# Expert lookup of a hybrid decoder step: the next tile's projections at three matmuls to a pair of calls, with the lookup's steps laid out anew

**Profile.** How to read it: one execution, slowest core, us unless ns; L and a number is a source line. 1 busy time by engine, 2 the same in 40 slices (tenths; PEclk the granted TensorE clock), 3 DMA queues, 4 the chain that set the end, 5 groups by cost and what they waited for, 6 DMA issues and landing times. The chain is left out here.

```text
span 3960.8 us, 33923 instructions
## 1 busy us (share of the span) xinstructions
PE 2314.9 (58%) x9722; PEld 797.2 (20%) x9722; DVE 2290.5 (58%) x5501; ACT 1128.1 (28%) x3649; POOL 1274.0 (32%) x1247
## 2 busy tenths in 40 slices
PE   7999826965564563464456456346445645534587
PEld 3555413433110110020011011002001101100133
DVE  4235134627487568558658756855965874685322
ACT  3222104411223223322322322332232232222233
POOL 0000021300444344344434434434443443444100
PEclk9899957988675675675567567568556756755799
DMA  2201137960999999999999999999999999999711
GB/s 98 87 28 54 35 128 251 348 236 14 399 417 421 400 410 421 421 385 421 422 395 422 422 405 412 421 421 394 421 421 395 422 421 391 409 421 421 272 54 46
DMA packets 216893, 1265.70 MB, mean 320 GB/s; under 512 B 27493, under 2 KB 30394, under 8 KB 81330
## 3 DMA queue, kind: packets, MB, share of 16 engines
q0 software_dynamic: 165008, 1147.82, 70.5%
q1 hardware_dynamic: 44410, 98.60, 7.3%
q10 hardware_dynamic: 7296, 17.21, 1.2%
HBM read 1241.58 MB, written 26.47 MB: 320 GB/s over the span
## 5 line engine op out<-in xcount | busy, mean ns | idle before, releaser
L2232 DVE CUSTOM_DVE_ANT_0 ex_ring<-ex_ring,ex_rows 128x1024 f32<-128x1024 f32 x1056 | 1290.9, 1223 | 877.1 <-DMA ex_ring<-in_expert_uv,ex_idx_cur 865.8
L2149 POOL DMA_INDIRECT ex_ring<-in_expert_uv,ex_idx_cur x1056 | 1164.0, 1102 | 1691.3 <-PE ex_acc L2271 1375.9
L2271 PE MATMUL ex_acc<-ex_ring,ex_diag 128*32 128x512 f32 x4224 | 888.5, 914 | 1192.2 <-ACT ex_diag L2187 1161.0
L2178 ACT ACTIVATE ex_act_out<-ex_dots 128x2 f32<-128x2 f32 x528 | 107.2, 203 | 1783.9 <-DVE ex_dots L2232 1783.6
L2271 PEld LDWEIGHTS ex_acc<-ex_ring,ex_diag 128*32 128x32 f32 x4224 | 108.7, 130 | 1919.0 <-ACT ex_diag L2187 1757.7
L1880 PE MATMUL ex_pk<-ex_w,ex_aT 128*128 128x512 f32 x576 | 280.7, 631 | 57.2 <-DVE ex_aT L1928 57.2
L2187 ACT ACTIVATE ex_diag<-ex_pick_row,ex_coef 128x32 f32<-128x32 f32 x1056 | 282.2, 314 | 49.3 <-ACT ex_coef L2181 0.8
L2181 ACT ACTIVATE ex_coef<-ex_act_out,ex_gate_cur 128x1 f32<-128x1 f32 x1056 | 253.3, 287 | 17.4
L293 PE MATMUL pj_bank<-pj_aT,pj_wbuf 128*128 128x512 f32 x512 | 224.7, 594 | 0.4 <-ACT pj_aT L408 0.4
L1861 PE MATMUL ex_pt<-ex_wo,ex_aT 128*128 128x512 f32 x288 | 153.5, 684 | 46.3 <-DVE ex_aT L1928 38.8
L2409 PE MATMUL fi_pg<-fi_wg,fi_aT 128*128 128x512 f32 x288 | 140.7, 646 | 32.5 <-PEq L76 32.5
(11 more groups left out here) (352 smaller groups left out, 2476.7 us busy)
## 6 DMA issues: line engine op xcount, KB each, us to landing
ex_ring<-in_expert_uv,ex_idx_cur POOLq DMA_INDIRECT x1056
at_ring<-in_cache_kT POOLq DMA_DIRECT2D x64, 256.0 KB, 6.3
at_ring<-in_cache_kT SPq DMA_DIRECT2D x64, 256.0 KB, 8.0
at_ring<-in_cache_v SPq DMA_DIRECT2D x64, 256.0 KB, 7.8
at_ring<-in_cache_v POOLq DMA_DIRECT2D x64, 256.0 KB, 6.3
pj_wbuf<-in_w_in SPq DMA_DIRECT2D x6, 2048.0 KB, 9.2
ex_ring<-in_w_queryT ACTq DMA_DIRECT2D x4, 2048.0 KB, 23.3
fi_x<-mid_h SPq DMA_DIRECT2D x10, 512.0 KB, 3.6
```

The costliest lines, as they stand in the source:

```text
L2149: pool.indirect_dma_start(ring[:, c % RING, :], None, t["expert_uv"], bass.IndirectOffsetOnAxis(idx_cur[k % 2][:, i:i + 1], 0)).then_inc(c ...
L2178: act.activation(act_out[:, half, :], dots[:, half, :], ACT.Gelu).then_inc(gelu_done, 1)
L2232: dve.tensor_tensor_reduce(out=u, in0=u, in1=rows[:, j, :], scale=1.0, scalar=0.0, op0=ALU.mult, op1=ALU.add, accum_out=dots[:, q % HALVES ...
L2271: mm = pe.matmul(acc[n][quarter(j), :], diag[:, q % HALVES, p, :], ring[:, c % RING, D + n * 512:D + (n + 1) * 512], start=False, stop=las ...
```

**Starting point.**

| what | value |
|---|---|
| time of the profiled execution | 3962.55 us |
| span of its profile | 3960.8 us |
| mean granted TensorE clock | 0.705 |
| busy: PE, DVE, ACT, POOL | 2314.9, 2290.5, 1128.1, 1274.0 us |
| gather issues (L2149) | 1056, from 984.5 to 3698.5 us |
| DMA rate in most slices of the gather | 421 or 422 GB/s |
| DMA rate in its lower slices | 385 to 412 GB/s |
| L2232, VectorE waiting for gathered rows | 865.8 us in all |
| L2149, POOL waiting for TensorE to free slots | 1375.9 us in all |
| L1880 scores | 576 matmuls, 280.7 us busy |
| L1861 output projection | 288 matmuls, 153.5 us busy |

**Task.**

```python
D_MODEL, N_KEYS, N_EXPERTS, PEER_HEADS, PEER_TOPK = 1024, 128, 128 * 128, 8, 16
h = h + jnp.concatenate([y_ssm, y_diff], axis=-1) @ w_out
m = rmsnorm(h, g_ffn)
h = h + peer(m, w_query, sub_keys, expert_u, expert_v)

def one(xt):                                   # 128 tokens
    q = (xt @ w_query).reshape(blk, PEER_HEADS, 2, D_KEY // 2)
    s = jnp.einsum('thcd,cnd->thcn', q, sub_keys)
    s1, i1 = lax.top_k(s[:, :, 0], PEER_TOPK)
    s2, i2 = lax.top_k(s[:, :, 1], PEER_TOPK)
    cand = (s1[..., :, None] + s2[..., None, :]).reshape(blk, PEER_HEADS, 256)
    cidx = (i1[..., :, None] * N_KEYS + i2[..., None, :]).reshape(blk, PEER_HEADS, 256)
    sc, pos = lax.top_k(cand, PEER_TOPK)
    idx = jnp.take_along_axis(cidx, pos, axis=-1)
    g = jax.nn.softmax(sc, axis=-1)
    act = jax.nn.gelu(jnp.einsum('thkd,td->thk', expert_u[idx], xt), approximate=False)
    return jnp.einsum('thk,thkd->td', g * act, expert_v[idx])
```

**Patch.** The side of TensorE yields after two matmuls and after one by turns (ten steps for the 16 matmuls of the projection, twenty for the 32 of the scores) instead of after every two (eight and sixteen). Nearly all pauses of the three sides get new lengths. Counted from 1, the steps in which things happen are these:

| step of | before | after |
|---|---|---|
| TensorE: first transposes | 9 | 5 |
| TensorE: projection | 13 to 20 | 13 to 22 |
| TensorE: second transposes | 30 | 41 |
| TensorE: scores | 34 to 49 | 49 to 68 |
| TensorE: rows copied | 104 | 117 |
| ScalarE: first copy, square, second copy | 11, 26, 33 | 9, 31, 43 |
| ScalarE: exponentials, gates from | 97, 103 | 114, 120 |
| VectorE: first copy, the two adds to h1 | 17, 25, 29 | 11, 25, 29 |
| VectorE: norm, second copy | 33, 37 | 39, 47 |
| VectorE: searches | 44 to 95 | 61 to 112 |
| VectorE: indices, division | 96 to 103, 104 | 113 to 120, 121 |

For the first tile ScalarE takes 36 steps, not 27, before the folding. VectorE takes 33 as before, and its norm is now step 39.

```diff
@@ front_tensor
-            yield from pause(8)
+            yield from pause(4)
             pe.wait_ge(x_in, 32 * (k + 1) + (16 * (REP - 1) if k == LAST else 0))
             turn()
-            yield from pause(4)
+            yield from pause(8)
             pe.wait_ge(taken_a, 2 * k + 1)
             pe.wait_ge(taken_v, 2 * k + 1)
...
                     if c == KT - 1:
                         mm.then_inc(projected, 1)
-                    if c % 2:
+                    if c % 3:
                         yield
             if k == 0:
                 fold_queries(pe)
-            yield from pause(9)
+            yield from pause(18)
             pe.wait_ge(m_ready, k + 1)
             turn()
-            yield from pause(4)
+            yield from pause(8)
...
                     if c == KT - 1:
                         mm.then_inc(scored, 1)
-                    if c % 2:
+                    if c % 3:
                         yield
-            yield from pause(54)
+            yield from pause(48)
             pe.wait_ge(ranked, PAIRS * (k + 1))
             copy_rows(pe, k, (0, 1))
@@ front_scalar
-            yield from pause(10)
+            yield from pause(8)
             take(2 * k + 1)
-            yield from pause(15)
+            yield from pause(22)
             act.wait_ge(h1_ready, 2 * (k + 1))
...
-            yield from pause(7)
+            yield from pause(12)
             take(2 * k + 2)
-            yield from pause(64)
+            yield from pause(71)
             act.wait_ge(ranked, PAIRS * (k + 1))
@@ front_vector
-            yield from pause(16)
+            yield from pause(10)
             take(2 * k + 1)
-            yield from pause(8)
+            yield from pause(14)
             for n in range(2):
...
                 yield from pause(4)
+            yield from pause(6)
             dve.wait_ge(rooted, k + 1)
...
-            yield from pause(4)
+            yield from pause(8)
             take(2 * k + 2)
-            yield from pause(7)
+            yield from pause(14)
             for n in range(PAIRS):
                 yield from search(dve, k, n, v)
@@ experts, ScalarE's program
-                for _ in range(27):
+                for _ in range(36):
                     next(first)
```

**Forecast.** The kernel was taken to be bound by the gather, at 421 GB/s in most slices. Nine tenths of some 53 us lost beside the projections, less 2, gave 46 us gained: 3916 us, range 3898 to 3942.

**Effect.** New time over old: 0.9959, so close to no change.

The changed kernel takes 3944.61 us (median of 7 runs, 3942.08 to 3951.06), the kernel before 3962.13 us (median of 7, 3956.4 to 3966.31). The ratio is 0.9959, 95% interval 0.9948 to 0.9971: faster by some 17 us, where 46 were forecast.

A forecast was written before the change was run, and what follows sets the result against it.

The forecast's parts named there:

- Some 53 us hang on the dips beside the projections: Gather beside each tile's projection: 242, 360 and 381 GB/s against 421 lose 6.7 us per tile, some 53 us over eight tiles.
- Nine tenths of these 53 us arrive in the time: Whole kernel: nine tenths of the 53 us lost beside the projections, less 2 us, are gained, 46 us.
- The cause is steps that meet too early.: Front of each tile: TensorE and ScalarE wait 4.9, 7.2 and 6.9 us for VectorE, holding back the ring.
- On the first tile the norm, now behind the folding of the query weights, costs 1 to 2 us.: First tile: VectorE now normalizes after the folding, costing 1 to 2 us once.
- A wait for the load of h1, which now comes sooner before its use, may cost 1 us or so a tile.: First transposes, moved to pair 2: only 6 us after h1's load was issued, not 20; 1 us or so a tile.
- The strongest way to the slower side: Tile fronts: late loads stall TensorE over 10 us, clock stays half, about 3985 us; slower by over 0.2% given 0.04.

**Why the prediction was wrong: the dips went as forecast, but half of what they had cost came back in other calls, mostly beside the search.**

The forecast was 3916 us, 46 us less than before; the time is 3944.61 us, 17.5 less, ratio 0.9959 (0.9948 to 0.9971). The direction was right. The size was not, and the time lies above the range of 3898 to 3942 us.

- **Some 53 us hang on the dips beside the projections.** Right as a measure of the place. A call is one gather of 1 MB, 128 to a tile. By the packets of the traces, calls 8 to 63 of the eight full tiles lost 53.9 us against 421 GB/s before and -0.7 us after. The stretch that moved 242 GB/s now moves 421.
- **Nine tenths of these 53 us arrive in the time.** This is the step that failed, and it is the main cause of the miss. It took a loss that vanishes in one place for time that vanishes from the sum. Calls 64 to 127 lost nothing before (-0.8 us) and lose 18.1 us after; calls 0 to 7 went from 2.9 to 10.2 us. That is 26.2 of 54.6 us given back, and the gather became only 26.8 us shorter (2714.0 to 2687.2).
- **Why it comes back.** Two things are needed, VectorE's top-16 search beside the calls and a gather without an idle spell; one run bears on each. With the search left out beside the calls the gather took 2668.2 us, 19.0 less, and calls 64 to 127 lost 6.5 us. (That kernel gathers the same rows in every tile. An effect of the rows is not excluded, but in calls 8 to 63 it lost no less than the changed kernel, -0.5 and -0.7 us.) With one gather per tile held back by some 10 us and the search kept, calls 64 to 127 lost nothing (-0.6 us) and 90 us beside the search ran at 421 GB/s, not 412. The 16 DMA engines then finished a call within 3.1 us of each other in calls 72 to 119, where in the changed kernel it is 6.5 us. The dips of the kernel before were such spells too: behind them it was 2.1 us, and the same search lost nothing. A likely reading, not shown by itself: in each search four calls in a row keep VectorE busy for 2.6 to 2.9 us, where one arrives in 2.49 us, so slots are given back late, and this only hurts where the foremost DMA engines have nothing left in hand. The DMA engines do not show as idle there (their busy share stays at 1.01); the loss shows as slow packets, 17.5 us of it, and whether these wait for work or are served slowly stays open. A hold is no remedy: that kernel took 3959.17 us.
- **"The cause is steps that meet too early."** Three waits of 5 to 7 us a tile were meant: TensorE asks twice for a tile that VectorE has not yet copied, and ScalarE asks for h1 before VectorE has finished it. Right as far as the new pauses go: with them alone and four matmuls to a pair the kernel took 3948.18 us with a gather of 2686.8 us, as good as the whole change. Incomplete as a cause: with the old pauses and three matmuls to a pair all three waits stayed, and the gather still took only 2696.9 us, 17.1 less, and the kernel 3949.21 us. In calls 8 to 63 the waits with sparser matmuls lose 37.7 of the 53.9 us, the dense matmuls without the waits 2.3. So the waits make the dips, and dense matmuls behind them make them deeper; the two parts of the change mend the same loss and do not add.
- **On the first tile the norm, now behind the folding of the query weights, costs 1 to 2 us.** Mis-sized. It cost 5.4 us (128.6 to 134.0 us from the first transposes to the first gather); with the norm put back ahead of the folding it was 128.5 us and the kernel took 3939.59 us. About half is TensorE's wait of 2.77 us for the norm, above the 1 to 2 us forecast. The other half was not in the sum at all: about 1 us behind the wait the granted clock fell from 1.00 to 0.50 (2.4 to 1.2 GHz), and the scores then took 6.5 us from their first matmul to the ninth, not 3.5.
- **A wait for the load of h1, which now comes sooner before its use, may cost 1 us or so a tile.** The wait is longer, about 5 us a tile, but its price is smaller. It lies in calls 0 to 7, whose loss grew by 7.3 us in eight tiles; but 4.7 of these went with the search, and with one gather per tile held back TensorE waited as long (40.0 us in seven tiles, 38.6 in the changed kernel) while calls 0 to 7 lost only 1.2 us more than before. By these two runs the load's share is at most 1.2 to 2.6 us in eight tiles. No run moved it alone.
- The sum as measured, by the profiles: 26.8 us of the gather less 5.4 of the first tile is 21.4 us, against 17.5 by the medians. The missing 4 us are not explained. The stages ahead ended 0 to 7 us later from one profile to another, and in all four with both parts of the change 4 to 7 us later than in the three without; no run shows why.

The strongest way to the slower side was that TensorE stalls for over 10 us on late loads and that the clock stays at half (1.2 GHz) while the matmuls are sparse. Neither came about: the wait for the load was 8.6 us at the longest, and the granted clock was 0.90 and 1.00 in the two stretches of 10 us from 1370 us on, which hold most of the projection of tile 1, so at the upper level, 2.4 GHz, most of the time.

**What to carry to other kernels.**

Where a queue is kept full through a ring of slots, don't add up its dips and book them as gain: look at what follows each dip, since behind an idle spell the DMA engines here stood closer together, and the next tightest stretch (here the search, at a full 421 GB/s before) may start to lose once the dip is gone. If two parts of a change relieve the same queue, don't add their gains: here 27.2 and 17.1 us of gather, each alone, made 26.8 together. And when steps of a schedule that also serves a serial start are moved, walk through that start with the new step numbers, and count with each new wait of TensorE what the lower clock behind it costs.

**What the runs showed of the hardware.**

- The 16 DMA engines of a stream of 1 MB gathers do not stay together. At full rate their deliveries of one call grew from 2.1 to 4.3 us apart within some 100 calls behind the dips of the kernel before; without idle spells they stood 6.5 us apart, half of the 13.4 us that a call takes from issue to landing. By the Trainium skill (DMA: Bandwidth & Descriptors, Latency and other measured facts) two of the engines, 7 and 15, are usually slower than the others; these traces don't name the engines, so no run here shows which ones lag.
- A packet of 8 KB takes 312 ns in the median, but some 900 of 135,168 took over 500 ns, up to 2.3 us, in both kernels. They moved with the losses: before most sat in calls 16 to 39, after in calls 0 to 7 and 72 to 127. With one hold per tile there were 415, without the search 470.
- The DMA share does not show this loss: in the 10 us at 405 GB/s it stood at 1.02, where it was 1.01 at 421. The GB/s column does. The deep dips it shows, as 0.63 at 242 GB/s.
- A short wait of TensorE can cost as much again in its clock: after 2.77 us of waiting the granted clock was 0.50 for 6.8 us, and matmuls that otherwise started 0.43 us apart started 0.85 us apart.
